# First output projection: six of eight column pairs as seven block products

**Profile.** One profiled execution on the slowest core, in us unless ns is written; L12 is line 12 of the kernel. 1 busy time (PEld: TensorE's weight loads), 2 busy tenths in 40 slices (PEclk: granted clock), 3 DMA queues, 4 the chain that ended last, 5 costly groups with the idle time before them and its releaser, 6 DMA issues.

```text
span 2406.2 us, 48916 instructions
## 1 busy us (share of the span) xinstructions
PE 2351.2 (98%) x20327; PEld 2216.9 (92%) x20327; DVE 1179.1 (49%) x2057; ACT 824.6 (34%) x1383; POOL 350.3 (15%) x509
## 2 busy tenths in 40 slices
PE   7999999999999999999989999999999999998997
PEld 6988988898999999999989999999989988878997
DVE  1236111222164345333487777777666666654343
ACT  1125121112142233111354444444455545543222
POOL 2002000593000000110110000000033323323000
PEclk9999999999999999999999999999999999999998
DMA  9985887576644435773444444444533333497222
GB/s 337 354 292 189 273 251 249 187 235 214 218 150 136 138 105 178 229 243 124 124 109 132 132 132 132 132 132 132 154 106 105 106 89 97 147 379 270 88 88 89
DMA packets 400917, 419.69 MB, mean 174 GB/s; under 512 B 21734, under 2 KB 353766, under 8 KB 398322
## 3 DMA queue, kind: packets, MB, share of 16 engines
q1 hardware_dynamic: 384610, 349.70, 46.0%
q0 software_dynamic: 16112, 67.14, 8.3%
HBM read 383.59 MB, written 55.27 MB: 182 GB/s over the span
## 4 chain that ended last, share of the span: by engine, by line
PE 93%; DVE 3%; ACT 1%; issue 1%; DMA 0%; POOL 0%; SPq 0%; ACTq 0%; DVEq 0%; POOLq 0%
PE acc L2473 44%; PE acc L2624 19%; PE acc L2651 8%; PE work L2388 4%; PE work L2677 3%; PE work L2328 3%; PE out_acc L2714 2%; PE work L2745 1%; PE acc L2328 1%; PE acc L2699 1%; PE work L2376 1%; PE acc L2758 1%; PE acc L2821 1%; PE out_acc L2709 1%; PE work L2668 1%
## 5 line engine op out<-in xcount | busy, mean ns | idle before, releaser
L2473 PE MATMUL acc<-h_hi,w_hi 128*128 128x260 f32 x2832 | 581.7, 287 | 2.5 <-DVE w_lo L1576 1.9
L1576 DVE TENSOR_TENSOR w_lo<-raw,w_hi 128x1024 fp32r<-128x1024 f32 (+1 forms) x220 | 272.7, 1240 | 624.1 <-ACT w_hi L1139 623.9
L2473 PE MATMUL acc<-h_hi,w_lo 128*128 128x260 f32 x2832 | 571.1, 283 | 0.0
L2473 PE MATMUL acc<-h_lo,w_hi 128*128 128x260 f32 x2832 | 570.1, 283 | 0.0
L1139 ACT ACTIVATE w_hi<-raw 128x1024 fp32r<-128x1024 f32 (+1 forms) x220 | 231.0, 1051 | 785.5 <-PE acc L2473 775.1
L2473 PEld LDWEIGHTS acc<-h_hi,w_hi 128*128 128x128 f32 x2832 | 436.3, 189 | 29.0 <-issue 27.6
L2473 PEld LDWEIGHTS acc<-h_hi,w_lo 128*128 128x128 f32 x2832 | 437.3, 189 | 0.0
L2473 PEld LDWEIGHTS acc<-h_lo,w_hi 128*128 128x128 f32 x2832 | 436.9, 189 | 0.0
L1909 DVE TENSOR_TENSOR block_lo<-block,block_hi 128x1024 fp32r<-128x1024 f32 x168 | 205.4, 1224 | 106.9 <-ACT block_hi L1381 106.8
L1381 ACT ACTIVATE block_hi<-block 128x1024 fp32r<-128x1024 f32 x168 | 177.6, 1058 | 191.2 <-DVE block L1944 64.5
L2624 PE MATMUL acc<-t_hi,block_hi 128*128 128x260 f32 x768 | 217.3, 283 | 3.5 <-DVE block_lo L1909 2.1
(11 more groups left out here) (415 smaller groups left out, 3487.6 us busy)
## 6 DMA issues: line engine op xcount, KB each, us to landing
ada<-in_w_ada SPq DMA_DIRECT2D x192, 512.0 KB, 4.8
block<-in_w_in_b SPq DMA_DIRECT2D x96, 512.0 KB, 4.6
raw<-in_w_in_a SPq DMA_DIRECT2D x64, 512.0 KB, 5.0
raw<-in_w_kv SPq DMA_DIRECT2D x48, 512.0 KB, 3.6
raw<-in_w_out_a SPq DMA_DIRECT2D x32, 512.0 KB, 3.5
raw<-in_w_in_b SPq DMA_DIRECT2D x32, 512.0 KB, 4.5
raw<-in_w_out_b SPq DMA_DIRECT2D x32, 512.0 KB, 3.6
pages_early<-in_cache_k_cmp SPq DMA_DIRECT2D x32, 256.0 KB, 4.3
```

The costliest lines, as they stand in the source:

```text
L1576: V.tensor_tensor(LO[j % 2][:, :, 0:n], RAW[j][:, :, 0:n], HI[j % 2][:, :, 0:n].bitcast(F32), ALU.subtract).then_inc(lo_ready, 1)
L2473: last = mm_(out[half][0:n, 0:HT], part[slot][:, kk, cols_], src[:, k, half * HT:(half + 1) * HT], start=(first and part is HI and src is ...
```

**Timings so far.**

| | before |
|---|---|
| time, median of three (lowest to highest) | 2405.91 us (2404.55 to 2407.8) |
| profiled execution: time, span | 2407.84 us, 2406.2 us |
| TensorE matmul (PE) busy | 2351.2 us, 98% of the span |
| TensorE weight load (PEld) busy | 2216.9 us, 92% |
| VectorE (DVE) busy | 1179.1 us, 49% |
| ScalarE (ACT) busy | 824.6 us, 34% |
| GpSimd (POOL) busy | 350.3 us, 15% |
| TensorE's granted clock, mean | 0.992 |
| chain that ended last, TensorE's share | 93% |

**Task.**

```python
def pool_mixer(h, prefix, qpos, w_in, w_grp, pool_scale, w_out):
    ...
    y = mixed * pool_scale * jax.nn.silu(z)
    return y @ w_out, u_ext[:, -POOL_BUF:]

def run_trunk(...):
    for l in range(DEPTH):                      # DEPTH = 2
        ...
        if l < N_A:                             # layer 0
            y, pref = pool_mixer(h, pool_prefix[l], qpos, w_in_a[l], w_grp[l], pool_scale[l], w_out_a[l])
        else:                                   # layer 1: attention
            y = nsa_mixer(h, qpos, ctx, w_in_b[l - N_A], w_out_b[l - N_A], rel_bias, prompt_mode)
        x = x + gate * y
```

**Change tried.** The first and the last column pair stay as they were. For the six between, the pair's weights form 2 x 2 blocks (k-tiles 0 to 7 and 8 to 15, by the two 128-column blocks) and the activations 2 x 2 blocks too (k-halves by column halves). Seven products of blocks, 24 matmuls each, and sums before and behind them take the place of eight. The four activation sums are made once, in place of `y`, and split into high and low parts. Of the four weight sums a pair needs, one is made by a GpSimd DMA that adds the block to what lies in the buffer; three are made by VectorE in place. The seven products run in the order P1, P4, P2, P5, P6, P7, P3; three of them accumulate on a bank that an earlier product filled.

```diff
+A_PAIR, A_PROD = 6, 7
+A_P1, A_P4, A_P2, A_P5, A_P6, A_P7, A_P3 = range(A_PROD)
+A_BUF = (0, 1, 2, 3, 3, 0, 2)
...
 SyncE:
-            quads(Q_OA, w_oa, 8)
+            quads(Q_OA, w_oa, 1)
+            def a_load(i, role):
+                k0, c0 = ((0, 0), (8, P), (8, 0), (0, P))[role]
+                at = 256 * i + c0
+                sp.dma_start(by_cols(RAW[role]), w_oa.rearrange("(k p) n -> p k n", p=P)[:, k0:k0 + 8, at:at + P]).then_inc(raw_full[role], 16)
+            def a_free(i, role):
+                last = A_PROD * (i - 2)
+                if i == 1:
+                    sp.wait_ge(lo_ready, 4 * Q_OA + role + 1)
+                elif role == 1:
+                    sp.wait_ge(s_sum, 3 * (i - 2) + 2)
+                elif role == 3:
+                    sp.wait_ge(s_sum, 3 * (i - 2) + 3)
+                    sp.wait_ge(lo_ready, a_count(last + A_P6))
+                else:
+                    sp.wait_ge(lo_ready, a_count(last + (A_P7 if role == 0 else A_P3)))
+            for i in range(1, A_PAIR + 1):
+                for role in (3, 0, 1, 2) if i == 1 else (1, 3, 0, 2):
+                    a_free(i, role)
+                    a_load(i, role)
...
 GpSimd:
+            for i in range(A_PAIR):
+                pool.wait_ge(raw_full[3], 16 * (Q_OA + i + 2))
+                at = 256 * (i + 1) + P
+                pool.dma_start(by_cols(RAW[3]), w_oa.rearrange("(k p) n -> p k n", p=P)[:, 8:KT, at:at + P], accum_op=ALU.add).then_inc(s_rel, 16)
+                if i < NH // 4:
+                    bias_table(i)
...
 ScalarE:
+            def a_hi(p):
+                i, s = divmod(p, A_PROD)
+                buffer = A_BUF[s]
+                if s in (A_P1, A_P4, A_P2):
+                    act.wait_ge(raw_full[buffer], 16 * (Q_OA + i + 2))
+                elif s == A_P5:
+                    act.wait_ge(s_rel, 16 * (2 + i + 1))
+                else:
+                    act.wait_ge(s_sum, 3 * i + {A_P6: 1, A_P7: 2, A_P3: 3}[s])
+                act.wait_ge(w_used, a_count(p - 2) if p > 1 else 4 * Q_OA + 3 + p)
+                nc.scalar.activation(by_cols(HI[p % 2]), by_cols(RAW[buffer]), ACT.Copy).then_inc(hi_ready, a_step(p))
+            for p in range(A_PROD * A_PAIR):
+                i, s = divmod(p, A_PROD)
+                if p + 1 < A_PROD * A_PAIR:
+                    a_hi(p + 1)
+                else:
+                    hi_a7(0)
+                if s in (A_P1, A_P5):
+                    act.wait_ge(w_used, a_count(p))
...
+                    nc.scalar.activation(copy[:, :], bank[:, 0:HT], ACT.Copy).then_inc(st_copied, 1)
+                if s in (A_P4, A_P5):
+                    square_a(2 * i + (s == A_P5))
...
 VectorE:
+            def a_sum(i, n):
+                if n == 0:
+                    dve.wait_ge(lo_ready, a_count(A_PROD * i + A_P5))
+                else:
+                    dve.wait_ge(s_sum, 3 * i + n)
+                    dve.wait_ge(lo_ready, a_count(A_PROD * i + (A_P1, A_P2)[n - 1]))
+                out, a, b, op = ((s2, s2, a11, ALU.add), (a11, s2, a22, ALU.subtract), (a12, a12, s2, ALU.add))[n]
+                V.tensor_tensor(out, a, b, op).then_inc(s_sum, 1)
+            def a_lo(p):
+                dve.wait_ge(hi_ready, a_count(p))
+                V.tensor_tensor(by_cols(LO[p % 2]), by_cols(RAW[A_BUF[p % A_PROD]]), by_cols(HI[p % 2]).bitcast(F32),
+                                ALU.subtract).then_inc(lo_ready, a_step(p))
+            def a_out(p):
+                q, s = divmod(p, A_PROD)
+                row = 2 * (q + 1)
+                dve.wait_ge(w_used, a_count(p))
+                if s == A_P2:
+                    dve.wait_ge(s_x1[row // 4], 16)
+                    row_add(row, 0, D[0][:, 0:HT]).then_inc(st_added, 1)
+                elif s == A_P6:
+                    dve.wait_ge(st_copied, 2 * q + 1)
+                    V.tensor_tensor(U2A[:, :], P1A[:, :], D[3][:, 0:HT], ALU.subtract).then_inc(st_added, 1)
+                elif s == A_P7:
...
             turn_a = resid(0, Q_OA, D_OA)
-            looped(dve, o, 7, turn_a, 7)
+            turn_a(0, {1: lambda: (t_sum_a(0), t_sum_a(1)), 2: lambda: (t_sum_a(2), t_sum_a(3)), 3: lambda: t_lo_a(3), 0: lambda: a_lo(0),
+                       "between": lambda: t_lo_a(0)})
+            for p in range(A_PROD * A_PAIR):
+                i, s = divmod(p, A_PROD)
+                if p + 1 < A_PROD * A_PAIR:
+                    a_lo(p + 1)
+                else:
+                    lo(Q_A7, 0)
+                if p < 2:
+                    t_lo_a(2 - p)
+                if s in (A_P2, A_P5, A_P6):
+                    a_sum(i, s - A_P2)
+                if s in (A_P2, A_P6, A_P7, A_P3):
+                    a_out(p)
+                if s in (A_P4, A_P5):
+                    square_sum_a(2 * i + (s == A_P5))
...
 TensorE:
-            pairs(Q_OA, D_OA, 8, (ys, 0))
+            for j in range(4):
+                quad(Q_OA, D_OA, j, (ys, 0))
+            def a_product(p):
+                i, s = divmod(p, A_PROD)
...
+                elif s == A_P6:
+                    wait(pe, st_added, 5 * (i - 1) + 3 if i else 0)
+                elif s == A_P7:
+                    pe.wait_ge(st_added, 5 * i + 2)
...
+                out = D[(0, 2, 0, 1, 3, 3, 1)[s]]
+                begin = s in (A_P1, A_P4, A_P5, A_P6)
+                pe.wait_ge(hi_ready, a_count(p))
+                for kk in range(8):
+                    for part, b in enumerate((b_hi, b_lo)):
+                        mm_(out[:, 0:HT], w_hi[:, kk, :], b[:, k0 + kk, at:at + HT], ...)
+                pe.wait_ge(lo_ready, a_count(p))
+                for kk in range(8):
+                    last = mm_(out[:, 0:HT], w_lo[:, kk, :], b_hi[:, k0 + kk, at:at + HT], start=False, stop=(kk == 7), skip_group_check=True)
+                last.then_inc(w_used, a_step(p))
+            for p in range(A_PROD * A_PAIR):
+                a_product(p)
+            pe.wait_ge(st_added, A_ADD)
+            for j in range(4):
+                quad(Q_A7, D_A7, j)
```

More of the change, by code:

```diff
@@ L125, in looped @@
     own.ended(turns)
-Q_U, Q_Z, Q_MIX, Q_OA, Q_KV, Q_G, Q_P, Q_H, Q_OB = 0, 8, 16, 18, 26, 38, 39, 81, 89
-D_U, D_Z, D_MIX, D_OA, D_KV, D_G, D_H, D_OB = 0, 8, 16, 24, 32, 44, 45, 53
-Q_END = 97
+Q_U, Q_Z, Q_MIX, Q_OA, Q_KV, Q_G, Q_P, Q_H, Q_OB = 0, 8, 16, 18, 32, 44, 45, 87, 95
+D_U, D_Z, D_MIX, D_OA, D_KV, D_G, D_H, D_OB = 0, 8, 16, 24, 26, 38, 39, 47
+A_PAIR, A_PROD = 6, 7
+Q_A7, D_A7 = Q_KV - 1, D_KV - 1
+A_0 = 4 * (Q_OA + 1)
+assert A_0 + 8 * A_PAIR == 4 * Q_A7
+A_P1, A_P4, A_P2, A_P5, A_P6, A_P7, A_P3 = range(A_PROD)
+A_BUF = (0, 1, 2, 3, 3, 0, 2)
+A_FEWER = 12 - A_PAIR
+A_ADD, A_COPY, A_SUM = 5 * A_PAIR, 2 * A_PAIR, 3 * A_PAIR
+Q_END = 103
 P_0 = 4 * Q_P
@@ L144, with a_count, a_step, square_order @@
 assert P_0 + N_PAIR * N_PROD == 4 * Q_H
-FEWER = Q_H - Q_P - N_PAIR
+FEWER = Q_H - Q_P - N_PAIR + A_FEWER
+def a_count(p):
+    i, s = divmod(p, A_PROD)
+    return A_0 + 8 * i + (8 if s == A_PROD - 1 else s + 1)
+def a_step(p):
+    return 2 if p % A_PROD == A_PROD - 1 else 1
+def square_order(n):
+    return n if n < 2 or n > 13 else n ^ 1
 S_P1, S_P5, S_P6, S_P4, S_P7, S_P2, S_P3 = range(N_PROD)
@@ L324, in build @@
         cursor[0] = c_at + 2 * T * 4
-        RT = [place(f"resid_tmp{i}", [P, TS]) for i in range(2)]
+        assert cursor[0] <= c_norm_end
+        TH_A = nc.alloc_sbuf_tensor_at("y_t_hi", [P, KT, T], F32R, offset=c_at)
+        TL_A = nc.alloc_sbuf_tensor_at("y_t_lo", [P, KT, T], F32R, offset=y_at)
+        cursor[0] = c_at + KT * T * 4
+        SUMA = place("square_sum_a", [P, T])
+        SQA = place("squares_a", [P, T])
+        cursor[0] = x_at + 14 * T * 4
+        P1A = place("a_product1_copy", [P, HT])
+        P5A = place("a_product5_copy", [P, HT])
+        U2A = place("a_u2", [P, HT])
+        assert cursor[0] <= x_at + KT * T * 4
         ZS = nc.alloc_sbuf_tensor_at("z_pool", [P, KT, T], F32, offset=x_at)
@@ L398, in build @@
         GD = place("gates_sample", [P, NBR])
+        RT = [place(f"resid_tmp{i}", [P, TS]) for i in range(2)]
+        assert c_at + KT * T * 4 + 2 * T * 4 <= cursor[0] - 64
         GF = nc.alloc_sbuf_tensor_at("gates_T", [48, T], F32, offset=keep_end - TS * NKV * NCMP * 4)
@@ L539, in build @@
         s_x1 = [sem(f"x_first_back{i}") for i in range(4)]
-        s_ph = sem("pooled_hi_ready")
-        s_pl = sem("pooled_split")
+        s_ph = sem("pooled_then_y_sums_hi_ready")
+        s_pl = sem("pooled_then_y_sums_split")
         kv_tr = sem("kv_turned")
@@ L715, in _ @@
                     load(Q_MIX + g // 2, 2 * (g % 2) + c, cols(A["w_grp"][0][g], 0, 256 * c))
-            quads(Q_OA, w_oa, 8)
+            quads(Q_OA, w_oa, 1)
[18 more added lines that the diff above has]
+                    a_load(i, role)
+            for j in (1, 3, 0, 2):
+                a_free(A_PAIR + 1, j)
+                sp.dma_start(RAW[j][:, :, :], cols(w_oa, j, 256 * (A_PAIR + 1))).then_inc(raw_full[j], 16)
             quads(Q_KV, w_kv, 12)
```

(203 more changed lines are left out.)

63 lines of the change are left out of this document (34 added, 29 removed).

**Estimate beforehand.** TensorE was taken to bound the stage, with nearly all the saving lost inside each pair. Terms of -1.5 + 5.5 + 2 = +6 us gave 2412 us, between 2400 and 2424 us.

**Effect.** Change in run time: +0.69%.

The changed kernel takes 2422.9 us (median of four, 2420.51 to 2424.82), the kernel before beside it 2405.53 us (four executions too): ratio 1.0069, 95% interval 1.0055 to 1.0083. It is 17.4 us slower. The profiled execution took 2420.51 us (span 2418.8 us) against 2407.84 us (span 2406.2 us), both with a mean granted clock of 0.992.

What follows compares the result with a forecast made beforehand.

Steps and rivals of the forecast that it cites:

- TensorE's share: Block products on TensorE: 24 matmuls take 2.88 us, seven products 20.2 us; six pairs would give back 17.3 us.
- the saving is eaten inside the pair: After P4, a serial ScalarE and VectorE chain of about 11.3 us, covered for 8.65 us; P7 waits some 2.7 us.
- the pair: Each of six block pairs: 5.77 + 11.3 + 5.77 = 22.8 us, about 1.5 us gained in all.
- the load of the next first block: Fetched behind the third sum and another load; 3.5 to 4.6 us, hardly any slack, up to 1 us a pair.
- the sum: The forecast's total against the kernel before: -1.5 + 5.5 + 2 = +6 us.
- the terms for the pairs and the last pair's start: Six pairs gain about 1.5 us, next-block loads cost 2 us, the last pair's late first weights 1 to 2 us.
- the start: Around the first block pair: four activation sums and splits, about 2.4 us each, crowd VectorE; some 4 us, once.

Runs made afterwards that it cites:

- the first four experiments: Changed kernel with first block fetched first, subtraction before third sum, no weight sums, or no activation sums, each alone: 2423.09, 2425.56, 2410.7, 2420.35 us.

**Why the prediction was right in its way and short in its size.**

The forecast was 2412 us, 6 us slower, between 2400 and 2424 us. The measured 2422.9 us are 17.4 us slower, nearly three times as much, and lie only 1.1 us inside the range. The direction and the reason were right, the sizes were not.

**The main cause.** The change makes the kernel 17.4 us slower (ratio 1.0069, 1.0055 to 1.0083) mainly because a block pair no longer lasts as long as its matmuls but as long as one round of a serial loop over five engines and queues: load P1's block, round it, P1, P4, then round, split and sum three times over. The round takes 23.9 us; the seven products need 20.2 us, an ordinary pair 23.07 us. So the 17.3 us of matmuls taken away give nothing back. This is shown by opening the loop, with work left out: with the block fetched first, the subtraction that frees P6's bank made before the third sum, and the adding transfer (GpSimd's DMA that makes the first weight sum) cut to an eighth, a pair took 21.7 us and the kernel 2409.01 us (ratio 1.0014, 1.0004 to 1.0023); with VectorE's three weight sums cut to one column as well, 21.16 us and 2402.58 us (0.9988, 0.9978 to 0.9998).

**Right: TensorE's share.** The forecast took 2.88 us for a product of 24 matmuls and 17.3 us for the six that go. A product takes 2.89 us. The whole program's TensorE busy time fell by 13.2 us, with slower first matmuls behind each wait in it.

**Right: the saving is eaten inside the pair.** The forecast had P7 wait some 2.7 us for a subtraction that comes behind three rounds of hi, lo and sum. It waited 2.35 us in five pairs and 3.0 us in the first.

**Mis-sized: the pair.** The forecast closed the loop at P7's bank, 5.77 + 11.3 + 5.77 = 22.8 us, and gave the load of the next first block "hardly any slack" and up to 1 us a pair, but put only 2 us into the sum. The load was the tightest: P1's block may be fetched only behind the third sum and behind another load, lands 5.4 to 5.6 us later, and closes a loop of 23.9 us. The forecast took 3.5 to 4.6 us for this load; by estimate the same round would then be 21.9 to 23.0 us, about as long as the loop at P7's bank. No run shows why the load takes longer here. A first pair of 26.4 us, four of 23.9 us on average and a sixth of 24.4 us up to the start of the last, ordinary pair (1.3 us of wait in it, forecast 1 to 2) make 146.2 us, against 6 x 23.07 = 138.4 us before: +7.8 us where the terms for the pairs and the last pair's start gave about +2 us.

**The loops lie close.** Fetching the first block first removed P1's waits (waits for rounded blocks fell from 4.0 to 0.3 us in all) and gained nothing (ratio 1.0072): the round through P7's bank took over, with stretches at half clock. Putting the subtraction before the third sum took 6.8 us off P7's waits and put 7.0 us on those for rounded blocks. A gain came only where work was left out: with the three weight sums cut alone the kernel took 2410.7 us, with the loops opened together 2409.01 us.

**About right: the start.** The forecast gave 4 us for the activation sums and their splits around the first block pair. TensorE waited 3.4 us before the first product, 0.2 us with the sums cut to one column. The first block pair is a further 2.5 us longer than the others, counted with the pairs above. That is not the sums or the clock: with the sums cut, and a granted clock of 0.97 to 1.00 there, P7 began 19.75 us after P1, exactly as in the changed kernel (17.06 us in its second pair). What stays is the sums' splits, of which VectorE runs three, 2.33 us each, between the weight splits of this pair; no run cuts them.

**Left out: the clock.** The rows up to the key/value projection give +12.1 us (0.2 before the stage, 3.4 for the wait, 7.8 for the pairs, the rest a short wait and refills), the span +12.6 us, the medians +17.4 us. The two profiled executions have the same mean clock, 0.992. But for the kernel before that one is slow: at 2407.84 us it is 2.3 us above the median, and 13 other executions, beside the first four experiments, average 0.995. For the changed kernel it is the fastest: its four executions took 2420.51 us at 0.992, 2421.73 at 0.990, 2424.08 at 0.988 and 2424.82 at 0.987. So about 12.6 us stand at an equal clock, and the other 4.8 us of the medians go along with mean clocks of 0.989 and 0.995. Half clock behind the new waits would fit this, and the trace of the kernel with the first block fetched first shows such stretches in five pairs; no run separates it.

**What to carry over.**

When a stage that TensorE fills is given less TensorE work by means of sums in place and reused buffers, add up the loop as well as the load: from a buffer's last reader through the refill, the rounding, the products and the sums back to the same buffer. Every such loop has to be shorter than the new, smaller TensorE time, and all of them count, since removing the longest only shows the next (here 23.9 us, then about 22.9 us by estimate and, opened, 21.7 us). A load queued behind one that must wait for a late sum inherits that wait; its place in the queue is part of the dependency.

**What the runs showed of the hardware.**

- The granted clock fell to half (1.2 GHz) for a few us right behind waits of TensorE of 1.9 to 3.4 us, in some executions and pairs and not in others: none of the five 2.35 us waits before P7 in the changed kernel's profile was followed by it, while in the kernel with the first block fetched first P7's 16 hi matmuls behind waits of 2.36 to 2.83 us took 3.1 to 3.8 us instead of 2.16 us. The Trainium skill's page "TensorE: Matmul & The Clock Gate" tells, under "HAM oscillation — how this bites in real kernels", of a loop in which the wait of every round brings the slow clock back; the trace of the kernel with the first block fetched first agrees, with a granted clock of 0.93 over a pair of 24.4 us.
- The adding transfer by GpSimd (512 KB) took 6.4 to 8.4 us from issue to landing and 1.6 us of GpSimd's own time; the 24 plain loads of the same size that SyncE made for the same six pairs took 3.7 to 7.7 us.
- The first 16 matmuls behind a short wait took 2.16 us at full clock, against 1.92 us in an unbroken run: by estimate a wait here costs about 0.24 us more than the wait itself.
